# Eleven waits in the transfer queue at the start of a two-layer encoder kernel

## The chip, the cores and the metric

The kernel runs on the eight cores of one Trainium2 chip. Each core runs the same program on its own 64 frames of the prompt and its own stream, and no core waits for another. Each has TensorE (PE in the profile, with its weight loads as PEld), VectorE (DVE), ScalarE (ACT), GpSimd (POOL) and SyncE (SP), and 16 DMA engines. The metric is the device time of the slowest core in microseconds, as the median of several runs.

## The reference

One inference step of a hybrid encoder layer, in float32. Cut to what matters here, for each group of frames x:

```
qkv, a, b, z, q_s, k_s, v_s, q_x, gate_pre = split(x @ w_in)
branch 1: causal depthwise convolution of width 4 and SiLU on q|k|v, then a gated delta rule over chunks of 64
branch 2: sliding-window attention (q_s, k_s, v_s)      branch 3: attention into 256 memory tokens (q_x)
u  = sum over branches of sigmoid(gate_b) * (branch_b @ w_branch[b])
x  = layer_norm(alpha * x + u @ w_o)
y  = layer_norm(alpha * x + relu(x @ w_up)^2 @ w_down)
```

The first things that the kernel computes are the v, q and k columns of `x @ w_in`, and their convolutions.

## The kernel before, in words

Each core holds 528 columns of x (a window of 512 frames and 16 of its stream), transposed to 8 k-tiles of 128 rows. The weights stream through in 142 loads of 128 x 1024 floats (512 KB), in the fixed order of `LOAD_ORDER`: loads 0 to 3 are v, 4 to 7 are q, 8 to 10 the first three of k, then z and so on. `PLAN` gives each load a slot of the ring; the first eight loads (`SLOTS + EARLY_SLOTS` = 3 + 5) go to slots that nothing has used yet.

A product in float32 is made of three rounded ones. ACT rounds a weight load into `ring_high` (`high_words`, L1161), DVE or, for q and z, POOL subtracts that from the load into `ring_low` (L1426, L1058), and TensorE multiplies high by high, high by low and low by high. x is split in the same way, piece by piece.

x comes in six pieces (`X_CHUNKS`): pieces 0, 1, 4 and 5 hold one k-tile (264 KB), pieces 2 and 3 hold two (528 KB). Load 0 comes in two halves of 256 KB, each right behind a piece of x. All of these, and all the loads, are issued by SP, whose instructions run in order; a wait there holds up everything behind it. SP issues the pieces of x, the halves and loads 1 to 7 with no wait. From load 8 on, a load waits until TensorE has used the load that was in its slot: load 8 for kv job 0, load 9 for kv job 1, and so on.

TensorE starts with `first_kv_job` (kv job 0: v, channels 0), which takes x as it comes, then `kv_job` 1 to 3 on loads 1 to 3, the q job on loads 4 to 7, kv job 4 on load 8 (the first of k), and so on. ACT evacuates each kv job into `kv_padded` (L1176 to L1178), DVE convolves it (`taps`, L1452 to L1455) and ACT applies SiLU. ACT's and DVE's own order is written out by hand. Before it waits for a job, each first does its share of the weight loads ahead:

```
def result(stage, i=0, more=AHEAD):
    high_words(ahead(stage, i, more))
    act.wait_ge(*done(stage, i))
    return ps[BANK[stage, i]]
```

With `AHEAD` = 4, `result("kv", 0)` casts every load up to load 4 before the evacuation of kv job 0; `result("kv", 1)` goes up to load 5, and so on. `high_words` waits for each load with `arrived(n)`. DVE does the low part of load 8 behind the convolution of kv job 3.

POOL loads two small tensors of convolution taps at the start. It then waits for the last piece of x, issues nine transfers of parameters (`params`, 0.8 MB together, L1043), and does the low parts of loads 4 to 7.

Of the kernel before, what the change touches and what calls it, by code (L numbers as in the profile page):

```python
# [44 lines left out]
SLOTS, EARLY_SLOTS, X_SLOTS, PAD_SLOTS, U_SLOTS, M_SLOTS, LATE_SLOTS = 3, 5, 4, 1, 4, 3, 2  # L45

X_CHUNKS = (0, 1, 2, 4, 6, 7)
FIRST_PARTS = {0: 0, 2: 1}
HIGHS = 5
AHEAD = 4  # L50
LOW_AHEAD = 3
# [130 lines left out]
def build(nc, xT, x_own, memT, w_all, w_ab, conv_w, conv_s, dt_b, a_log, norm_w, sinks_p, sinks_s, ln, s0,  # L182
          ckT, cv, cmkT, cmv, consts, win_mask,
          o_y, o_ps, o_pconv, o_pk, o_pv, o_pmk, o_pmv, o_ss, o_sconv, o_skT, o_sv):
    with ExitStack() as ctx:
# [4 lines left out]
        def sem(name):  # L190
            if name not in semaphores:
                semaphores[name] = ctx.enter_context(nc.semaphore(name))
            return semaphores[name]
# [3 lines left out]
        def said_by(name, n=1):  # L197

            for once, names in (("act_once", ACT_ONCE), ("dve_once", DVE_ONCE)):
                if name in names:  # L200
                    return sem(once), names.index(name) + 1
            return sem(name), n
# [10 lines left out]
        def new(name, cols, at=None, dtype=F32):  # L213

            if at is None:
                at = top[0]
                top[0] += -(-cols // 8) * 8
                assert base + 4 * top[0] <= nc.sbuf_usable_end, (name, top[0])
            return nc.alloc_sbuf_tensor_at(name, [P, cols], dtype, offset=base + 4 * at)[:, :]
# [119 lines left out]
        ring_low = [new(f"ring_low{i}", LOAD, at, F32R) for i, at in enumerate(ring_at)]  # L339
        ring_high = [new(f"ring_high{i}", LOAD, dtype=F32R) for i in range(HIGHS)]  # L340
        assert base + 4 * top[0] <= nc.sbuf_usable_end, top[0]
# [44 lines left out]
        def first_half(part):  # L386
            return slice(part * LOAD // 2, (part + 1) * LOAD // 2)

        def arrived(n):

            return sem(f"w_in{PLAN[n][0]}"), 16 * (PLAN[n][1] - (PLAN[n][0] == 0))
# [19 lines left out]
        def low_ready(n):  # L411

            if low_on_pool(n):
                return sem("w_low_pool"), POOL_LOWS.index(n) + 1
            return sem("w_low"), DVE_LOWS.index(n) + 1

        def done(stage, i=0):

            return (sem("once_mm"), ONCE[stage]) if stage in ONCE else (sem(f"{stage}_mm"), i + 1)
# [3 lines left out]
        def _(pe):  # L423
# [17 lines left out]
            def weights(name, i):  # L441
# [6 lines left out]
                pe.wait_ge(*low_ready(n))  # L448
                return ring_high[SPLIT_AT[n] % HIGHS], ring_low[PLAN[n][0]]

# [519 lines left out]
        @block.sync  # L970
        def _(sp):
            def load(n):
                slot, turn = PLAN[n]
                if turn > 1:

                    name, count = freed[TURNS[slot][turn - 2]]
                    sp.wait_ge(sem(name), count)
                if n == FIRST_X:

                    sp.wait_ge(*done("vs"))  # L980
                    sp.wait_ge(*said_by("own_kept"))
                if n == FIRST_U:

                    sp.wait_ge(*done("wt", LAST))
                if n == FIRST_LATE:

                    sp.wait_ge(*done("oi"))
                if n == DIAG_IN:

                    sp.wait_ge(sem("kk_out"), NT)  # L990
                    for b, t0, t1, e in DIAG_RUNS:
                        rows, dst = slice(BLK * b, BLK * b + BLK), diag_n[H * e:H * (e + t1 - t0), :]
                        sp.dma_start(dst.rearrange("r (i j) -> i r j", i=BLK), N20[rows, H * t0:H * t1, rows]  # L993
                                     ).then_inc(sem("diag_st"), 16)
                if n == DIAG_IN + 1:

                    sp.wait_ge(sem("diag_st"), 16 * len(DIAG_RUNS))
                    sp.wait_ge(sem("sub_set"), 2)
                    sp.dma_start(subN_flat[0:SUBP, :], diag_n.rearrange("(p g) x -> p (g x)", g=2)).then_inc(sem("diag_in"), 16)
                if n == FIRST_PAD:  # L1000

                    sp.wait_ge(sem("diag_t_st"), 16)
                if n == FIRST_M:

                    sp.wait_ge(*done("oms"))
                    sp.wait_ge(sem("out_st"), 16 * 11)
                if n == LOAD_AT["wo", 0]:

                    sp.dma_start(x1[0:OWN, :], x_own).then_inc(sem("ln1_in"), 16)
                    for j in range(2):  # L1010
                        sp.dma_start(lnr[0:OWN, j, :], ln[j:j + 1, :].to_broadcast([OWN, DM])).then_inc(sem("ln1_in"), 16)
                if n == LOAD_AT["up", 24]:

                    sp.wait_ge(sem("x1_out"), 2)
                    for j in range(2):
                        sp.dma_start(lnr[0:OWN, j, :], ln[2 + j:3 + j, :].to_broadcast([OWN, DM])).then_inc(sem("ln2_in"), 16)
                sp.dma_start(ring[slot], w_all[n]).then_inc(sem(f"w_in{slot}"), 16)

            for j, c in enumerate(x_chunks):
                sp.dma_start(x_flat[:, c], xT[:, c]).then_inc(sem(f"x{j}_in"), 16)  # L1020
                if j in FIRST_PARTS:
                    part = first_half(FIRST_PARTS[j])
                    sp.dma_start(ring[0][:, part], w_all[0][:, part]).then_inc(sem(f"first{FIRST_PARTS[j]}_in"), 16)
            for n in range(1, len(LOAD_ORDER)):
                load(n)

            for dst, src, ready, count in ((o_ps, S_flat, "s_out", NBLK), (o_ss, S0_flat, "ss_out", 1)):
                sp.wait_ge(sem(ready), count)
                sp.dma_start(dst, src).then_inc(sem("state_st"), 16)
            for half in range(2):  # L1030
                c = slice(512 * half, 512 * half + 512)
                sp.wait_ge(sem("y_out"), half + 1)
                sp.dma_start(o_y[:, c], x1[0:OWN, c]).then_inc(sem("y_st"), 16)

            sp.wait_ge(sem("y_st"), 16 * 2)
            sp.wait_ge(sem("state_st"), 16 * 2)
            sp.wait_ge(sem("out_st"), 16 * 11)
# [3 lines left out]
        def _(pool):  # L1041
# [10 lines left out]
            def low_words(last):  # L1052

                for n in lows:
                    slot, high = PLAN[n][0], SPLIT_AT[n]

                    pool.wait_ge(sem("w_high"), high + 1)
                    pool.tensor_tensor(ring_low[slot], ring[slot], ring_high[high % HIGHS], ALU.subtract  # L1058
                                       ).then_inc(sem("w_low_pool"), 1)
# [80 lines left out]
        def _(act):  # L1140
# [10 lines left out]
            def high_words(count):  # L1151

                while taken[0] < min(count, len(SPLIT)):
                    m, n = taken[0], SPLIT[taken[0]]
                    taken[0] += 1
                    act.wait_ge(*arrived(n))
                    if m >= HIGHS:

                        name, turn = freed[SPLIT[m - HIGHS]]
                        act.wait_ge(sem(name), turn)  # L1160
                    act.copy(ring_high[m % HIGHS], ring[PLAN[n][0]]).then_inc(sem("w_high"), 1)  # L1161

# [22 lines left out]
            for j, c in enumerate(x_chunks):  # L1185
                act.wait_ge(sem(f"x{j}_in"), 16)
                act.copy(xp_flat[0][:, c], x_flat[:, c]).then_inc(sem("x_high"), 1)
                if j in FIRST_PARTS:
                    part = first_half(FIRST_PARTS[j])
                    act.wait_ge(sem(f"first{FIRST_PARTS[j]}_in"), 16)  # L1190
                    inst = act.copy(ring_high[0][:, part], ring[0][:, part])
# [651 lines left out]
```

## Time and profile before

| what | value |
|---|---|
| time, median of 3 runs | 408.36 us (407.97 to 410.31) |
| the profiled execution's own time | 410.49 us |
| its span (slowest core, core 3) | 408.6 us |
| spans of the other cores | 401.2 to 404.7 us |
| mean granted TensorE clock, core 3 | 0.960 of full speed |
| busy shares on core 3 | PE 93%, DVE 72%, ACT 55%, POOL 14% |
| mean transfer rate on core 3 | 205 GB/s |

The profile is one execution, recorded on every core. The span runs from the first to the last instruction of a core; the time has a little around it. A chain of work that ended last is followed back from the end, at each step to what released it, so the shares in it are shares of the end. The granted clock is what TensorE got, 1.00 for 2.4 GHz and 0.50 for 1.2 GHz. In the view of transfers, the time of a transfer runs from its issue to the landing of its last part.

### The profile page before, as it was taken

What the parts mean: (1) busy time and instruction counts of PE and PEld (TensorE: products, weight loads), DVE (VectorE), ACT (ScalarE), POOL (GpSimd) and SP (SyncE); (2) the same over time, 40 slices, a digit from 0 to 9 for tenths busy, and PEclk for the clock granted to TensorE, in tenths of its full rate; (3) what the DMA queues carried; (4) which work ended last, traced back from release to release, by engine and by line L of the source; (5) the groups of instructions that cost most, each with busy time, mean ns of one, the idle gap of its engine ahead of it and who ended that gap; (6) DMA issues with size and microseconds to landing.
All of it is one profiled execution on the core that took longest, in us unless ns stands there. A gap on an engine that the chain in (4) does not pass through costs nothing.

```text
span 408.6 us, 5883 instructions; the slowest of 8 cores (401.2 to 408.6 us)
## 1 busy us (share of the span) xinstructions
PE 381.0 (93%) x2235; PEld 286.0 (70%) x2235; DVE 292.5 (72%) x403; ACT 223.6 (55%) x368; POOL 58.2 (14%) x76
## 2 busy tenths in 40 slices
PE   6999799999999999999989999997798999999992
PEld 4898698786854987779878666665465666666661
DVE  2669968426466994283735878689886999998974
ACT  3554530359823933916442765545445888887750
POOL 2444743030352054000000000000000000000000
PEclk9799899999999889999969999999898999999998
DMA  7983821008727658553150699988583999999931
GB/s 205 345 228 141 247 70 45 2 4 245 267 69 219 208 150 241 200 174 115 53 201 8 207 300 322 288 300 283 197 269 131 296 321 319 351 348 323 340 146 32
DMA packets 26553, 83.85 MB, mean 205 GB/s; under 512 B 5491, under 2 KB 5731, under 8 KB 26397
## 3 DMA queue, kind: packets, MB, share of 16 engines
q1 hardware_dynamic: 24749, 79.38, 59.9%
q0 software_dynamic: 1776, 4.09, 3.9%
q8 instruction: 18, 0.29, 0.3%
q14 instruction: 10, 0.08, 0.1%
HBM read 82.03 MB, written 1.55 MB: 205 GB/s over the span
## 4 chain that ended last, share of the span: by engine, by line
PE 67%; DVE 15%; DMA 6%; ACT 4%; issue 4%; SPq 3%; DVEq 0%
PE psum L475 46%; PE psum L607 8%; DMA ring<-w_all 4%; DVE ring_low L1426 3%; DVE conv_acc L1454 2%; PE psum L884 2%; PE psum L868 2%; DVE sub_terms L1556 2%; PE psum L649 1%; PE psum L488 1%; DMA sub_n<-diag_n 1%; DVE sub_t L1557 1%; SPq L1020 1%; DVE conv_acc L1452 1%; SPq L993 1%
## 5 line engine op out<-in xcount | busy, mean ns | idle before, releaser
L1161 ACT CAST ring_high<-ring 128x1024 fp32r<-128x1024 f32 x131 | 135.6, 1053 | 60.3 <-PE psum L475 40.2
L1426 DVE TENSOR_TENSOR ring_low<-ring,ring_high 128x1024 fp32r<-128x1024 f32 x121 | 144.7, 1236 | 12.8 <-ACT ring_high L1161 11.6
L475 PE MATMUL psum<-x_parts_high,ring_high 128*128 128x264 f32 x112 | 32.8, 292 | 3.3 <-DVE ring_low L1426 2.9
L475 PE MATMUL psum<-x_parts_high,ring_low 128*128 128x264 f32 x112 | 32.5, 290 | 0.0
L475 PE MATMUL psum<-x_parts_low,ring_high 128*128 128x264 f32 x112 | 32.4, 290 | 0.0
L1058 POOL TENSOR_TENSOR ring_low<-ring,ring_high 128x1024 fp32r<-128x1024 f32 x10 | 25.5, 2551 | 31.6 <-ACT ring_high L1161 31.5
L475 PE MATMUL psum<-ring_high,x_T_high 128*80 128x512 f32 x64 | 26.0, 407 | 0.4 <-DVE x_T_low L1439 0.4
L475 PE MATMUL psum<-ring_low,x_T_high 128*80 128x512 f32 x64 | 25.8, 403 | 0.0
L475 PE MATMUL psum<-ring_high,x_T_low 128*80 128x512 f32 x64 | 25.7, 402 | 0.0
L475 PE MATMUL psum<-ring_high,hidden_T_high 128*80 128x512 f32 x64 | 25.2, 394 | 0.0
L475 PE MATMUL psum<-ring_low,hidden_T_high 128*80 128x512 f32 x64 | 25.1, 392 | 0.0
L475 PE MATMUL psum<-ring_high,hidden_T_low 128*80 128x512 f32 x64 | 25.1, 392 | 0.0
L475 PEld LDWEIGHTS psum<-x_parts_high,ring_high 128*128 128x128 f32 x112 | 21.8, 195 | 3.8 <-DVE ring_low L1426 3.4
L475 PEld LDWEIGHTS psum<-x_parts_low,ring_high 128*128 128x128 f32 x112 | 21.8, 195 | 0.0
L475 PEld LDWEIGHTS psum<-x_parts_high,ring_low 128*128 128x128 f32 x112 | 21.7, 194 | 0.0
L475 PE MATMUL psum<-ring_high,x_own_high 128*80 128x512 f32 x48 | 19.9, 414 | 0.0
L475 PE MATMUL psum<-ring_high,x_own_low 128*80 128x512 f32 x48 | 18.9, 394 | 0.0
L475 PE MATMUL psum<-ring_low,x_own_high 128*80 128x512 f32 x48 | 18.9, 393 | 0.0
L1452 DVE TENSOR_SCALAR conv_acc<-kv_padded,conv_taps 128x531 f32<-128x531 f32 x8 | 5.5, 689 | 15.6 <-ACT kv_padded L1178 15.4
L1176 ACT COPY kv_padded<-psum 128x264 f32<-128x264 f32 x8 | 3.0, 376 | 24.8 <-PE psum L475 24.8
L1454 DVE SCALAR_TENSOR_TENSOR conv_acc<-kv_padded,conv_taps,conv_acc 128x531 f32<-128x531 f32 x16 | 14.4, 898 | 0.6
L524 PE MATMUL psum<-still 128*128 128x256 f32 x42 | 13.5, 464 | 0.9 <-DVE still L1406 0.9
(410 smaller groups left out, 816.2 us busy)
## 6 DMA issues: line engine op xcount, KB each, us to landing
ring<-w_all SPq DMA_DIRECT2D x141, 512.0 KB, 8.9
ln_rows<-ln SPq DMA_DIRECT2D x4, 320.0 KB, 9.2
x_window<-xT SPq DMA_DIRECT2D x4, 264.0 KB, 8.3
x_window<-xT SPq DMA_DIRECT2D x2, 528.0 KB, 8.8
mem_T<-memT POOLq DMA_DIRECT2D x1, 1024.0 KB, 10.5
ring<-w_all SPq DMA_DIRECT2D x2, 256.0 KB, 6.2
cst<-consts POOLq DMA_DIRECT2D x1, 512.0 KB, 8.2
cache_mem_k_T<-cmkT POOLq DMA_DIRECT2D x1, 512.0 KB, 6.4
```

What stands on the lines that cost most here:

```text
L475: mm = pe.matmul(out, stands[x], moves[w], start=start and n == 0, stop=stop and n == 2)
L488: mm = pe.matmul(ps[b][0:rows, :], lhsT(k), w[:, c], start=k == 0, stop=k == ksteps - 1)
L524: pe.matmul(ps[bank][:, 0:256], still.to_broadcast([P, P]), still.to_broadcast([P, 256]), start=True, stop=True)
L607: mm = pe.matmul(b[0:rows, h, 0:cols], lhsT(h), rhs(h), start=True, stop=True)
L868: mm = pe.matmul(b[rows, h, :], WT[:, t, h, rows], S[:, h, :], start=True, stop=True)
L884: mm = pe.matmul(b[:, h, :], KD[rows, t, h, :], UV[rows, t, h, :], start=True, stop=True)
L1058: pool.tensor_tensor(ring_low[slot], ring[slot], ring_high[high % HIGHS], ALU.subtract).then_inc(sem("w_low_pool"), 1)
L1161: act.copy(ring_high[m % HIGHS], ring[PLAN[n][0]]).then_inc(sem("w_high"), 1)
L1426: dve.tensor_tensor(ring_low[slot], ring[slot], ring_high[m % HIGHS], ALU.subtract).then_inc(sem("w_low"), 1)
L1452: then_wait(dve.tensor_scalar(dst, src[:, 0:n], tap[:, 0:1], None, ALU.mult))
L1454: then_wait(dve.scalar_tensor_tensor(dst, src[:, w:w + n], tap[:, w:w + 1], dst, ALU.mult, ALU.add))
L1556: then_wait(dve.tensor_tensor(terms, row, subT[0:SUBP, :, 0:i, 0:i], ALU.mult))
```

## The change

Nothing is moved or taken out; SP gets eleven waits. Pieces 2, 3, 4 and 5 of x wait for the landing of piece 0, piece 1, piece 2 and the second half of load 0. Load 1 waits for piece 3, load 2 for piece 5, and each of loads 3 to 7 for the load two before it. The halves of load 0 have no wait of their own: the second follows piece 2. From load 8 on all is as it was.

```diff
+X_BEHIND = {2: "x0_in", 3: "x1_in", 4: "x2_in", 5: "first1_in"}
...
             for j, c in enumerate(x_chunks):
+                if j in X_BEHIND:
+                    sp.wait_ge(sem(X_BEHIND[j]), 16)
                 sp.dma_start(x_flat[:, c], xT[:, c]).then_inc(sem(f"x{j}_in"), 16)
                 if j in FIRST_PARTS:
                     part = first_half(FIRST_PARTS[j])
                     sp.dma_start(ring[0][:, part], w_all[0][:, part]).then_inc(sem(f"first{FIRST_PARTS[j]}_in"), 16)
             for n in range(1, len(LOAD_ORDER)):
+                if n == 1:
+                    sp.wait_ge(sem("x3_in"), 16)
+                if n == 2:
+                    sp.wait_ge(sem("x5_in"), 16)
+                if 2 < n < SLOTS + EARLY_SLOTS:
+                    sp.wait_ge(*arrived(n - 2))
                 load(n)
```

## Rows read from the trace of the kernel before

**Rows 1.** Chain that ended last, core 3, first 60 us: start, us, what

```profile
8.40 15.55 DMA ring<-w_all
...
24.93 0.37 ACT kv_padded L1176
...
25.76 2.06 DVE conv_acc L1452
...
44.97 1.15 DVE ring_low L1426
...
46.16 7.60 PE psum L475 x48
...
54.05 5.96 PE psum L475 x49
```

**Rows 2.** Timeline of ACT, core 3: start, us; in brackets idle before, releaser

```profile
3.80 0.63 ACT L1187 CAST x_parts_high<-x_window 128x528 fp32r<-128x528 f32 x1 [1.78 <-DMA x_window<-xT]
8.67 0.63 ACT L1187 CAST x_parts_high<-x_window 128x528 fp32r<-128x528 f32 x1 [2.77 <-DMA x_window<-xT]
...
15.40 0.63 ACT L1187 CAST x_parts_high<-x_window 128x528 fp32r<-128x528 f32 x1 [1.33 <-DMA x_window<-xT]
17.48 1.05 ACT L1161 CAST ring_high<-ring 128x1024 fp32r<-128x1024 f32 x1 [1.45 <-DMA ring<-w_all]
...
23.98 1.05 ACT L1161 CAST ring_high<-ring 128x1024 fp32r<-128x1024 f32 x1 [2.30 <-DMA ring<-w_all]
```

**Rows 3.** Timelines of ACT and PE: two rows of core 0, two of core 5

```profile
21.81 1.05 ACT L1161 CAST ring_high<-ring 128x1024 fp32r<-128x1024 f32 x1 [1.30 <-DMA ring<-w_all]
...
44.17 0.39 PE L475 MATMUL psum<-x_parts_high,ring_high 128*128 128x264 f32 x1 [0.55 <-DVE ring_low L1426]
...
24.39 1.05 ACT L1161 CAST ring_high<-ring 128x1024 fp32r<-128x1024 f32 x1 [3.17 <-DMA ring<-w_all]
...
46.57 0.39 PE L475 MATMUL psum<-x_parts_high,ring_high 128*128 128x264 f32 x1 [2.43 <-DVE ring_low L1426]
```

**Rows 4.** Timeline of PE, core 3: first matmuls of kv job 1 and kv job 4

```profile
20.07 0.28 PE L475 MATMUL psum<-x_parts_high,ring_high 128*128 128x264 f32 x1
...
46.16 0.39 PE L475 MATMUL psum<-x_parts_high,ring_high 128*128 128x264 f32 x1 [2.91 <-DVE ring_low L1426]
```

**Rows 5.** Transfers, core 3: piece 0, half 0, half 1 (last column us to landing)

```profile
x_window<-xT SPq DMA_DIRECT2D x1, 264.0 KB, 3.0
...
ring<-w_all SPq DMA_DIRECT2D x1, 256.0 KB, 4.1
...
ring<-w_all SPq DMA_DIRECT2D x1, 256.0 KB, 8.3
```

**Rows 6.** Loads issued at 172-197, 280-291, 206.35 and 39-43.5 us, core 3

```profile
ring<-w_all SPq DMA_DIRECT2D x7, 512.0 KB, 3.3
...
ring<-w_all SPq DMA_DIRECT2D x6, 512.0 KB, 4.4
...
ring<-w_all SPq DMA_DIRECT2D x1, 512.0 KB, 5.2
...
ring<-w_all SPq DMA_DIRECT2D x4, 512.0 KB, 7.0
```

**Rows 7.** Busy time by stretch, core 3; last three: granted clock, DMA share, GB/s

```profile
15.00:22.00 7.00, 7.00 (x51) 6.78 (x50) 3.90 (x5) 3.78 (x4) 4.74 (x9) 0.92 1.00 336
22.00:33.00 11.00, 11.00 (x94) 11.00 (x93) 8.03 (x7) 5.33 (x12) 4.87 (x2) 1.00 0.77 200
280.00:292.00 12.00, 8.64 (x41) 5.07 (x39) 11.40 (x14) 6.89 (x8) 0.00 (x0) 1.00 0.72 228
46.90:50.30 3.40, 3.40 (x18) 3.40 (x17) 3.40 (x2) 1.08 (x2) 3.40 (x2) 0.50 0.95 286
```

**Rows 8.** Timeline of POOL, core 3: the first of the nine parameter transfers

```profile
15.66 0.53 POOL L1043 DMA_DIRECT2D cst<-consts  x1 [7.83 <-DMA x_window<-xT]
```

## The prediction

> **What bounds the kernel now.** I read the spans and clocks of the cores first: core 3 is the slowest, at 408.6 us. Then the chain of work that ended last, in its first 60 us [rows 1]. It runs from SP through one transfer, issued at 8.40 us and under way for 15.55 us. That is load 4, the first quarter of q, found by counting: SP's queue holds six pieces of x, two halves of load 0 and then loads 1, 2, 3 and 4. Next comes the evacuation of kv job 0 on ACT (24.93), the convolution on DVE (25.76), and 20.40 us after that start, at 46.16, TensorE's kv job 4. The last link in front of it is DVE's low part of load 8 (44.97).
>
> Why load 4 holds up job 0 is seen on ACT [rows 2]. `result("kv", 0)` first rounds the weights up to four loads ahead, so the cast of load 4 at 23.98, 2.30 us of waiting for DMA, stands ahead of the evacuation, though TensorE had left kv job 0 by 20.07 [rows 4]. Other cores show the same: on core 0 that cast starts at 21.81 and kv job 4 at 44.17, on core 5 at 24.39 and 46.57 [rows 3]. The distances are 22.36 and 22.18 us, on core 3 22.18. So **kv job 4 starts 22.2 us after load 4 lands**, over landings 2.6 us apart, and this is the lever of the change. TensorE waits at that point, 2.91 us on core 3, 0.55 on core 0, 2.43 on core 5 [rows 3, 4].
>
> Now the landings. Piece 0 of x, alone at first, took 3.0 us from issue; half 0 of load 0 took 4.1; half 1, issued at 2.60 behind four other SP transfers, took 8.3 and so landed at 10.9 [rows 5]. Piece 1 was issued at about 1.7 and only cast at 8.67, piece 5 at 15.40 [rows 2]. Everything is in the queue by 10.5 us, and the engines move 336 GB/s from 15 to 22 us, at a share of 1.00. But from 22 to 33 us it is 200 GB/s at 0.77 [rows 7], although loads 4 to 7 were issued long ago: I read this as some of the sixteen engines having run dry while others still owe their part, since a load counts as landed only when all have.
>
> **The change part by part.** Instructions stay the same and in the same order; 11 waits are added on SP. Nothing else is issued by SP, so what is queued behind a wait is only the next transfers: x pieces and loads 1 to 7, then load 8 (free since kv job 0) and later ones. ACT waits for all of them; POOL waits for piece 5 before it issues its nine parameter transfers, at 15.66 now [rows 8]. Two chains form. One goes piece 1, piece 3, load 1, load 3, load 5, load 7; the other piece 0, then piece 2 and half 1 together, piece 5, load 2, load 4, load 6. By my count three transfers are under way among the x pieces and two among the loads.
>
> The prices of 512 KB come from later in the trace [rows 6]. Seven loads issued one by one took a median of 3.3 us, six with two or three under way 4.4, four that shared the engines with POOL's transfers 7.0. The first of a burst of four took 5.2.
>
> Along the second chain, in us:
> - Piece 0 lands at 3.8 as now [rows 2]. Piece 2 (528 KB) follows at once at 4.4: 8.2. Half 1 behind it, half as large, adds some 0.8: 9.0. Bounds: 7.8 by the lone price, 10.9 as now.
> - Piece 5, 264 KB, between 3.0 and 4.1 [rows 5], I take 3.5: 12.5. Bounds 10.8 and 15.0.
> - Load 2 at 4.4: 16.9. Bounds, at 3.3 and 5.2: 14.1 and 20.2.
> - Load 4: POOL's parameters, issued from piece 5's landing, now fall beside it, so I take a value between 4.4 and 7.0, nearer to the first because the four loads of the 7.0 had more of their own kind in front of them: 5.3. It lands at **22.2**. Bounds, at 3.3 and 7.0: 17.4 and 27.2.
>
> Against 23.98 that is 1.8 us earlier on core 3; against cores 0 and 5 it is 0.4 later and 2.2 earlier. On the path: all of it, since kv job 4 starts 22.2 us after. What comes earlier elsewhere is worth nothing by itself. Piece 3 lands near 10 instead of 12.4, load 1 near 14.4 instead of 17.5; with its cast (1.05) and low part (1.23, the size of the 1.15 in [rows 1]) TensorE can begin kv job 1 at about 16.8 instead of 20.07 [rows 4]. It then reaches the end of q 3.3 us earlier too and waits longer for DVE. This is also the cap on the gain: TensorE was ready for kv job 4 at 43.25 (46.16 less 2.91), would be at 40.0, so the most that can come off core 3 is 6.2 us, whatever the landings. Loads 5 to 8 hold nobody: ACT now casts load 6 only after convolution 0.
>
> Cost of the longer wait: after its 2.91 us core 3 ran at a granted clock of 0.50, that is 1.2 GHz, from 46.9 to 50.3 [rows 7], and kv job 4 took 7.60 us where the next one took 5.96 [rows 1]: 1.64 us. By the sum TensorE's idle time there grows by 3.3 − 1.8 = 1.5 us on every core. Core 3 already pays this price; for the others I take between nothing and 1.64. Core 5 waited 2.43 us and shows no such stretch, so some of them will pay. They have room: the next slowest core is at 404.7, 3.9 us below core 3. The SP waits themselves cost a semaphore each, hidden behind transfers that are under way.
>
> After kv job 4 nothing is tied to absolute time: the ring and all later transfers wait on the use of earlier loads, so a shift there is a shift of the end.
>
> **The sum.** The profiled execution took 410.49 us, 1.9 more than its span and 2.1 more than the median of 408.36, so core 3 is a somewhat slow specimen. 410.49 − 1.8 is 408.7; the same step on the median is 408.36 − 1.8 = **406.6 us**.
>
> **The rivals.**
> *No gain in the landing.* The lag may belong to the slow engines and not to the crowd: then they have as much to carry as before and load 4 lands at 23 to 24. The share of 0.77 in [rows 7] speaks for it, the 5.2 against 3.3 us for the first of a burst [rows 6] against it, since there later transfers slowed an earlier one. Or the landing gains and the clock takes it back. Either way 408.4, within 0.5.
> The Trainium skill, "DMA: Bandwidth & Descriptors", section "Queues, rings and completion order", says that each engine takes the descriptors of one ring in order. By that rule alone an earlier transfer loses nothing to later ones on its queue, and holding them back returns nothing: 408.4. The burst row disagrees as far as it goes, so I give this less than the forecast.
>
> *A larger gain.* If loads under way in pairs cost what lone ones do, load 4 lands at 17.4 and the cap decides: 6.2 us on core 3, but some clock loss on all, so 403.5 or so. For it: the window from 280 to 292 us moved only 228 GB/s [rows 7], so its loads were held up by something other than a full pipe. Against: eight cores start together here.
>
> *Slower.* Two loads under way do not fill the engines: 228 GB/s against the 336 that the open queue reaches. If POOL's transfers take their share too, as in the 7.0 us row, load 4 lands at 26 to 27: kv job 4 starts 2 to 3 us later, the cores that had no half clock gain one, and the time is 411. It decides from a landing later than 24 us.
>
> **How the numbers follow.** Forecast (0.5 to 4 us off) 0.46; no gain 0.28; larger gain 0.13; slower 0.13. One per cent, 4.1 us, is about what this kernel's measurement can tell from no change. Over 1% faster needs the larger gain and a little of the forecast's edge: 0.14. Over 1% slower is the worst part of the last rival: 0.06. Same: 0.80. The range leaves a tenth at each end: 403.6, which takes in most of the larger gain, to 411.0, the slower case.
>
> **What would show it.** In the changed kernel's trace: piece 1 cast by about 6 us instead of 8.67; piece 5 at 12 to 13; load 4's cast at 21 to 23 on all cores with less spread than 21.8 to 24.4; the first convolution 1.8 us after that cast and kv job 4 22.2 us after it; TensorE's wait there longer than now; POOL's parameters issued from 12.5. I am wrong if load 4 lands after 24, if the 22.2 us do not hold (another link takes over between), or if the half clock spreads to the slowest core and costs more than the landing gives.

## Result: 415.15 us, slower by 1.6%

The changed kernel took 415.15 us, the median of 4 runs (412.63 to 416.63), against 408.49 (407.97 to 410.31, 4 runs) before: a ratio of 1.0159, with a 95% interval of 1.0111 to 1.0207. The forecast was 406.6, with 411.0 as the upper end of the range. The profiled execution took 416.63 us. In most executions of the experiments below one die ran at a lower granted clock, so there the landings and the start of kv job 4 are compared, and spans only of cores with a mean granted clock over 0.955.

The spans and clocks in the changed kernel. All cores are longer, not one:

```profile
core 0: 410.2 us, clock 0.963
...
core 3: 410.6 us, clock 0.962
core 4: 409.9 us, clock 0.969
core 5: 414.8 us, clock 0.963
```

The mean span of the eight cores went from 404.2 to 411.4 us, by 7.2. The chain that ended last on the slowest core, core 5, in its first 60 us (start, us, what; "..." marks lines left out), answers to [rows 1]:

```profile
0.75 2.96 DMA x_window<-xT
...
4.09 6.01 DMA ring<-w_all
...
10.12 4.28 DMA x_window<-xT
...
14.42 7.95 DMA ring<-w_all
...
22.38 8.08 DMA ring<-w_all
...
31.44 0.37 ACT kv_padded L1185
...
32.27 2.05 DVE conv_acc L1461
...
51.39 1.14 DVE ring_low L1435
...
52.58 7.50 PE psum L476 x47
```

This is the second chain of the prediction, link by link: piece 0, half 1, piece 5, load 2, load 4, then the evacuation of kv job 0, the convolution, kv job 4. Where one long transfer stood before, five stand in a row, each issued by the landing of the one ahead; load 4 lands at 30.46 us.

ACT on core 3, against [rows 2], shows the same landings at the casts (start, us; in brackets the idle time before):

```profile
6.75 0.63 ACT L1196 CAST x_parts_high<-x_window 128x528 fp32r<-128x528 f32 x1 [1.33 <-DMA x_window<-xT]
...
14.70 0.64 ACT L1196 CAST x_parts_high<-x_window 128x528 fp32r<-128x528 f32 x1 [0.15 <-DMA x_window<-xT]
17.24 1.05 ACT L1170 CAST ring_high<-ring 128x1024 fp32r<-128x1024 f32 x1 [1.89 <-DMA ring<-w_all]
22.14 1.05 ACT L1170 CAST ring_high<-ring 128x1024 fp32r<-128x1024 f32 x1 [3.85 <-DMA ring<-w_all]
25.13 1.05 ACT L1170 CAST ring_high<-ring 128x1024 fp32r<-128x1024 f32 x1 [1.94 <-DMA ring<-w_all]
28.21 1.05 ACT L1170 CAST ring_high<-ring 128x1024 fp32r<-128x1024 f32 x1 [2.02 <-DMA ring<-w_all]
```

Piece 1 comes 1.92 us earlier than before (8.67 there), piece 5 0.70 earlier, load 1 0.24, and then load 4 is 4.23 us later (23.98 there). The ground is lost between load 1 and load 4.

The stretches of core 3, in the form of [rows 7] (the last three columns: granted clock, DMA share, GB/s), of before for the first line, of the changed kernel for the three after it:

```profile
7.00:15.00 8.00, 5.45 (x22) 4.32 (x21) 3.99 (x5) 3.83 (x5) 0.46 (x3) 0.65 1.00 332
```

```profile
7.00:15.00 8.00, 4.12 (x20) 3.52 (x20) 4.24 (x5) 3.98 (x6) 0.46 (x4) 0.75 0.89 236
15.00:22.00 7.00, 7.00 (x44) 6.71 (x43) 2.22 (x3) 1.39 (x2) 4.71 (x9) 0.79 0.97 249
22.00:33.00 11.00, 11.00 (x93) 11.00 (x92) 5.42 (x4) 6.62 (x11) 3.66 (x2) 1.00 0.77 215
```

From 7 to 15 us the engines now move 236 GB/s in place of 332, from 15 to 22 us 249 in place of 336: over these 15 us 1.4 MB less (8 x 96 + 7 x 87 KB), the size of more than two and a half loads. From 22 to 33 us, where the loads held back could have gained, the share is 0.77, as before.

POOL on core 3, against [rows 8], begins the parameters a little earlier, since piece 5 lands earlier:

```profile
14.97 0.53 POOL L1052 DMA_DIRECT2D cst<-consts  x1 [7.54 <-DMA x_window<-xT]
```

On TensorE of core 5, against [rows 3, 4], there are now three waits before and at kv job 4 (in brackets, us and what ended it), and a stretch at half clock behind them:

```profile
41.13 0.47 PE L476 MATMUL psum<-ring_high,x_parts_high 128*83 128x512 f32 x1 [2.17 <-ACT kv_padded L1187]
...
47.91 0.46 PE L476 MATMUL psum<-ring_high,x_parts_high 128*83 128x512 f32 x1 [2.40 <-POOL ring_low L1067]
...
52.58 0.39 PE L476 MATMUL psum<-x_parts_high,ring_high 128*128 128x264 f32 x1 [3.05 <-DVE ring_low L1435]
```

```profile
53.00:56.40 3.40, 3.40 (x18) 3.40 (x17) 3.40 (x2) 1.40 (x2) 3.34 (x2) 0.50 0.13 48
```

Before, core 5 had one wait of 2.43 us there and no half clock. By the clock records one core of eight had a stretch at half clock between 30 and 60 us before, and all eight have at least one now.

### The profile page after: what moved, and what is told of

Same layout as the page of the kernel before. It is cut to its first block, busy times and chain, and to the rows that moved or that the text cites. A ratio compares the mean times of both kernels' runs of the same rounds, so it can differ in the third digit from the quotient of the medians.

```text
span 414.8 us, 5883 instructions; the slowest of 8 cores (409.9 to 414.8 us)
## 1 busy us (share of the span) xinstructions
PE 381.6 (92%) x2235; PEld 284.7 (69%) x2235; DVE 292.3 (70%) x403; ACT 223.3 (54%) x368; POOL 58.2 (14%) x76
## 4 chain that ended last, share of the span: by engine, by line
PE 71%; DVE 12%; DMA 7%; ACT 6%; issue 4%; DVEq 0%; SPq 0%
PE psum L476 47%; PE psum L608 8%; DMA ring<-w_all 5%; PE psum L489 4%; DVE conv_acc L1463 2%; DVE ring_low L1435 2%; PE psum L885 2%; PE psum L869 2%; DMA x_window<-xT 2%; PE psum L650 1%; ACT k_rest L1294 1%; PE psum L614 1%; DVE conv_acc L1461 1%; DVE off_T L1554 1%; DVE conv_acc L1464 1%
## 5 line engine op out<-in xcount | busy, mean ns | idle before, releaser
L1435 DVE TENSOR_TENSOR ring_low<-ring,ring_high 128x1024 fp32r<-128x1024 f32 x121 | 144.6, 1235 | 20.8 <-ACT ring_high L1170 19.7
L476 PE MATMUL psum<-x_parts_high,ring_low 128*128 128x264 f32 x112 | 32.5, 290 | 0.0
L476 PEld LDWEIGHTS psum<-x_parts_high,ring_high 128*128 128x128 f32 x112 | 21.9, 195 | 5.9 <-DVE ring_low L1435 5.4
L476 PE MATMUL psum<-ring_high,x_T_low 128*80 128x512 f32 x64 | 25.7, 402 | 0.0
L476 PE MATMUL psum<-ring_high,hidden_T_high 128*80 128x512 f32 x64 | 25.2, 394 | 0.0
L476 PEld LDWEIGHTS psum<-x_parts_low,ring_high 128*128 128x128 f32 x112 | 21.9, 195 | 0.0
L489 PE MATMUL psum<-ring,x_own_kept 128*80 128x512 f32 x32 | 15.9, 648 | 0.0
L1463 DVE SCALAR_TENSOR_TENSOR conv_acc<-kv_padded,conv_taps,conv_acc 128x531 f32<-128x531 f32 x16 | 14.4, 898 | 0.6
## 6 DMA issues: line engine op xcount, KB each, us to landing
mem_T<-memT POOLq DMA_DIRECT2D x1, 1024.0 KB, 11.4
```

What stands on the lines that cost most here:

```text
L476: mm = pe.matmul(out, stands[x], moves[w], start=start and n == 0, stop=stop and n == 2)
L489: mm = pe.matmul(ps[b][0:rows, :], lhsT(k), w[:, c], start=k == 0, stop=k == ksteps - 1)
L1435: dve.tensor_tensor(ring_low[slot], ring[slot], ring_high[m % HIGHS], ALU.subtract).then_inc(sem("w_low"), 1)
L1463: then_wait(dve.scalar_tensor_tensor(dst, src[:, w:w + n], tap[:, w:w + 1], dst, ALU.mult, ALU.add))
```

## The experiments

Landings below are means over the eight cores of each trace, in us from the start of the core; "span" is the mean over the cores that count by the bound above, from all executions of that kernel, with their number (the changed kernel's are from the first chip, all others from the chips of the experiments).

| kernel | half 1 | piece 5 | load 2 | load 4 | last parameter | kv job 4 | span (cores) |
|---|---|---|---|---|---|---|---|
| before | 11.4 | 15.2 | 18.4 | 22.9 | 31.8 | 45.2 | 403.0 (150) |
| changed | 10.2 | 14.6 | 21.9 | 28.4 | 27.3 | 50.6 | 410.5 (32) |
| e1_params_late | 10.3 | 14.7 | 19.7 | 25.0 | 40.4 | 50.7 | 410.4 (39) |
| e2_before_params_late | 11.3 | 15.1 | 18.4 | 21.5 | 32.5 | 45.5 | 404.1 (22) |
| e3_x_waits_only | 9.9 | 15.3 | 18.8 | 23.4 | 32.0 | 45.7 | 405.7 (26) |
| e4_load_waits_only | 11.2 | 13.9 | 21.6 | 27.7 | 26.2 | 49.8 | 409.9 (6) |
| e5_four_loads | 10.0 | 14.5 | 20.8 | 27.7 | 31.7 | 50.0 | 410.4 (31) |
| e6_small_late | 9.9 | 14.3 | 21.5 | 26.9 | 40.3 | 51.6 | 410.9 (18) |
| e7_evac_early | 11.1 | 15.0 | 18.1 | 22.1 | 30.9 | 43.5 | 402.2 (30) |
| e8_evac_early_params_2 | 11.3 | 14.8 | 18.3 | 21.2 | 32.1 | 44.0 | 402.4 (28) |
| e9_evac_early_again | 11.1 | 14.9 | 18.0 | 22.0 | 30.7 | 43.5 | 401.8 (34) |
| e10_x_waits_evac_early | 9.9 | 15.3 | 18.6 | 23.2 | 32.7 | 44.4 | 403.2 (32) |
| e11_after_evac_early | 10.0 | 14.3 | 21.3 | 27.6 | 26.6 | 48.7 | 409.0 (30) |
| e12_four_loads_params_late | 9.9 | 14.3 | 19.8 | 23.4 | 36.3 | 47.5 | 407.6 (14) |
| e13_no_cap | 10.0 | 14.2 | 21.3 | 28.8 | 31.1 | 50.9 | 411.2 (14) |
| e14_cap_only | 11.2 | 14.6 | 17.4 | 26.6 | 27.2 | 48.8 | 408.7 (22) |
| e15_no_cap_params_late | 10.0 | 14.2 | 20.1 | 23.5 | 36.4 | 47.5 | 407.5 (14) |
| e16_before_params_early | 11.3 | 14.9 | 20.1 | 27.3 | 28.0 | 49.4 | 408.9 (16) |

### Waits or parameters: e1_params_late, e2_before_params_late

The changed kernel, and the kernel before, with POOL's parameters held behind load 4 instead of piece 5:

```diff
-            pool.wait_ge(sem(f"x{len(x_chunks) - 1}_in"), 16)
+            pool.wait_ge(*arrived(4))
```

> The changed kernel, but POOL issues its nine parameter transfers only when load 4 has landed, not when x has. Theory A (two loads under way are slow because the parameters share the engines with them): loads 2 and 4 take about 4.4 us each instead of 8, load 4 lands near 23.4, kv job 4 starts near 45.6 and the time is 408 to 410. Theory B (two loads under way are too few by themselves): they still take 7 to 8 us, load 4 lands at 28 to 30, the time is 413 to 415.

> The kernel before with the same later parameters. Theory A: load 4 loses the company of the first parameter transfer and lands 0 to 2 us earlier, at about 22; the time is 406.5 to 408.5. Theory B: the parameters do not matter to a full queue, no change, 408.5.

With the two kernels these make a square for load 4: 22.9 and 21.5 us (parameters early, late) without the waits, 28.4 and 25.0 with them. The waits alone cost 3.5 us, and the parameters cost 1.4 in the open queue and 3.4 in the held one. So both take part in the landing of load 4, which came between the two theories of e1, and in e2 about where theory A had it.

The time followed neither: e1 took 416.20 to 417.22 us in the three executions in which all eight cores count, no better than the changed kernel, where theory A had 408 to 410. kv job 4 came 25.7 us behind load 4 in e1 and 24.1 in e2, not 22.1. On all cores of e2 and on four of e1 (24.0) the convolution stood still on DVE, as told under the hardware below. On the other four cores of e1 (26.5 to 27.9) the late parameters themselves lie on the path: ACT rounds `w_ab`, one of the nine, ahead of evacuating kv job 3, and waits for them. Core 4 (start, us; in brackets the wait):

```profile
43.04 0.24 ACT L1207 CAST w_ab_high<-w_ab 128x64 fp32r<-128x64 f32 x1 [2.30 <-DMA window_mask<-win_mask]
```

### Which waits: e3_x_waits_only, e4_load_waits_only

The waits on the pieces of x alone, and those on the loads alone:

```diff
+                if j in X_BEHIND:
+                    sp.wait_ge(sem(X_BEHIND[j]), 16)
```

```diff
+                if n == 1:
+                    sp.wait_ge(sem("x3_in"), 16)
+                if n == 2:
+                    sp.wait_ge(sem("x5_in"), 16)
+                if 2 < n < SLOTS + EARLY_SLOTS:
+                    sp.wait_ge(*arrived(n - 2))
```

> Only the four waits between pieces of x; loads 1 to 7 follow piece 5 with no wait. Theory A: the loads are deep in the queue before the parameters come, load 4 lands at 22 to 24, the time is 407 to 409.5. Theory C (the waits of x lose the time, since the engines move 219 instead of 332 GB/s from 7 to 15 us): load 4 lands at 26 or later, the time is 411 to 413.

> Only the waits of loads 1 to 7; x is issued at once as before. Theory A: the parameters meet loads 2 to 4 again, load 4 lands at 27 to 29, the time is 412 to 415. Theory C: load 4 lands at 23 to 24, the time is 408 to 409.5.

The waits on x move load 4 by 0.5 us, those on the loads by 4.8; both landings came as theory A had them. The waits on x do what they are for on one transfer: half 1 lands 1.5 us earlier. Piece 5 does not. In e3, as in the changed kernel, core 3 moves less from 7 to 15 us, but it is back at 308 GB/s right behind:

```profile
7.00:15.00 8.00, 4.19 (x22) 3.75 (x22) 4.20 (x5) 3.44 (x5) 0.16 (x2) 0.86 0.84 226
15.00:22.00 7.00, 6.39 (x43) 5.88 (x43) 2.52 (x4) 2.86 (x4) 4.74 (x9) 0.92 1.01 308
```

So the first lull alone is not what makes load 4 late. The span of e3 is 2.7 us longer than before, and its one execution in which all eight cores count took 410.74 us (forecast 407 to 409.5), though kv job 4 starts only 0.5 later; where the rest comes from was not tried.

### How deep, and which parameters: e5_four_loads, e6_small_late

Four loads under way in place of two; and, in the changed kernel, seven of the nine parameter transfers (all but the first two, the large ones) held behind load 4:

```diff
-                if 2 < n < SLOTS + EARLY_SLOTS:
-                    sp.wait_ge(*arrived(n - 2))
+                if 4 < n < SLOTS + EARLY_SLOTS:
+                    sp.wait_ge(*arrived(n - 4))
```

```diff
-            for dst, src in params:
+            for j, (dst, src) in enumerate(params):
+                if j == 2:
+                    pool.wait_ge(*arrived(4))
                 load(dst, src, "par_in")
```

> The changed kernel with up to four loads under way: loads 3 and 4 follow load 2 with no wait, loads 5 to 7 wait for the load four before. Theory A' (the parameters overtake whatever is not yet in the queue): loads 3 and 4 are in the queue before the parameters, load 4 lands at 23 to 24.5, kv job 4 starts at 45 to 47, the time is within 1 per cent of before. Theory B (holding back costs as such): load 4 at 26 or later, 1 per cent slower.

> The changed kernel, but of the nine parameter transfers only the two large ones (640 KB together) go when x has landed, the seven small ones (0.2 MB) when load 4 has. If bytes hold the loads up, load 4 still lands at 27 to 28; if it is the small transfers one after the other, it lands at 25 to 26.

Twice the depth wins back only 0.7 us of 5.5 with the parameters where they are, as theory B had it. The seven small transfers account for 1.5 of the 3.4 us that holding all nine gives; load 4 came between the two forecasts, and that settles nothing between the bytes of the transfers and their number. kv job 4 gained nothing in e6: it starts at 51.6 us, 24.1 or more behind load 4 on every core.

### Without the depth, without the late issue: e13_no_cap, e14_cap_only

The changed kernel with the waits of loads 3 to 8 taken out, so that from load 2 on the queue is open; and the kernel before with only these waits put in:

```diff
-                if 2 < n < SLOTS + EARLY_SLOTS:
-                    sp.wait_ge(*arrived(n - 2))
```

```diff
+                if 2 < n < SLOTS + EARLY_SLOTS:
+                    sp.wait_ge(*arrived(n - 2))
```

> The changed kernel without the waits of loads 3 to 8 on the load two ahead of them; the pieces of x and loads 1 and 2 wait as in the change. From load 2 on the queue is open again, at about 14.6 us. Theory (what is not through when the parameters start pays for it, whatever the depth; the ground is lost by the late issue of loads 1 and 2): load 4 lands at 26 to 28 us, as with four under way (27.7), and kv job 4 starts at 48.5 to 50. Rival (it is the depth that costs): load 4 lands at 23 to 24.5 us and kv job 4 starts near 46, within 1 us of before.

> The kernel before, with the waits of loads 3 to 8 on the load two ahead alone; the pieces of x and loads 1 and 2 are queued at once. Loads 1 and 2 should land at 16.8 and 18.4 us as before, so that load 3 is issued at about 17 and load 4 at about 18.5, against 19 and 22 in the changed kernel. Theory (the late issue of loads 1 and 2 is what costs): load 4 lands at 24 to 25.5 us and kv job 4 at 46 to 47.5. Rival (the depth costs): load 4 at 26 to 28 us, kv job 4 at 48.5 to 50.

Here my theory of the late issue fell as it stood. The late issue of loads 1 and 2, together with the waits on x, gives the whole loss without the depth (28.8, later than the theory's 26 to 28), but the depth of two by itself gives 3.7 us of it too (26.6, as the rival had it), and all together no more (28.4). What they share is when loads 3 and 4 are issued: at 14.6 and 15.1 us in e13 and at 16.1 and 17.4 in e14, means over the cores, against 14.5 and 14.9 for the first parameter. They have hardly begun when the parameters start to move.

### The parameters against the loads: e12_four_loads_params_late, e15_no_cap_params_late, e16_before_params_early

The first two are e5 and e13 with the parameters held behind load 4 (the edit of e1). The third is the kernel before with nothing on SP, and the parameters let go five microseconds earlier:

```diff
-            pool.wait_ge(sem(f"x{len(x_chunks) - 1}_in"), 16)
+            pool.wait_ge(sem("x2_in"), 16)
```

> The changed kernel with four loads under way instead of two, and with the parameter transfers held until load 4 has landed. With two under way and late parameters load 4 landed at 25.0 us, in the open queue with late parameters at 21.5. If the depth of two is what costs there, load 4 lands at 22 to 23 us; if it is that loads 1 and 2 are issued late (behind pieces 3 and 5 of x), so that the engines have idled between 10 and 18 us already, it stays at 24 to 25.

> The run without the depth waits once more (pieces of x and loads 1 and 2 wait as in the change, no other load does), with the parameter transfers held until load 4 has landed. Theory (a load that is not through when the parameters start is carried along with them, and neither wait costs much by itself): load 2 lands near 19.5 us and the next two 1.5 to 2 us apart behind it, load 4 at 22.5 to 23.5 us against 28.8 with the parameters at their old place. Rival (the late issue itself costs, by engines that stood idle before): load 4 at 25 us or later.

> The kernel before with no wait on the Sync engine, and the parameter transfers let go when piece 2 of x has landed (about 10 us) instead of piece 5 (15.2). Theory (what counts is which loads are through when the parameters start): with an open queue and no transfer held back, load 4 still lands late, at 25.5 to 28 us, and kv job 4 starts at 47.5 to 50. Rival (the waits on the Sync engine are what costs, the parameters only add their bytes): load 4 stays within 1 us of 22.9.

Casts of loads 1 to 4 on ACT of core 3. The late issue with the parameters at their place (e13), then with late parameters (e15), then the open queue with early ones (e16):

```profile
17.01 1.05 ACT L1168 CAST ring_high<-ring 128x1024 fp32r<-128x1024 f32 x1 [2.15 <-DMA ring<-w_all]
22.21 1.05 ACT L1168 CAST ring_high<-ring 128x1024 fp32r<-128x1024 f32 x1 [4.16 <-DMA ring<-w_all]
24.54 1.05 ACT L1168 CAST ring_high<-ring 128x1024 fp32r<-128x1024 f32 x1 [1.28 <-DMA ring<-w_all]
27.64 1.05 ACT L1168 CAST ring_high<-ring 128x1024 fp32r<-128x1024 f32 x1 [2.05 <-DMA ring<-w_all]
```

```profile
16.93 1.05 ACT L1168 CAST ring_high<-ring 128x1024 fp32r<-128x1024 f32 x1 [1.45 <-DMA ring<-w_all]
20.58 1.05 ACT L1168 CAST ring_high<-ring 128x1024 fp32r<-128x1024 f32 x1 [2.60 <-DMA ring<-w_all]
22.30 1.05 ACT L1168 CAST ring_high<-ring 128x1024 fp32r<-128x1024 f32 x1 [0.68 <-DMA ring<-w_all]
24.68 1.05 ACT L1168 CAST ring_high<-ring 128x1024 fp32r<-128x1024 f32 x1 [1.32 <-DMA ring<-w_all]
```

```profile
16.40 1.05 ACT L1161 CAST ring_high<-ring 128x1024 fp32r<-128x1024 f32 x1 [1.31 <-DMA ring<-w_all]
18.72 1.05 ACT L1161 CAST ring_high<-ring 128x1024 fp32r<-128x1024 f32 x1 [1.27 <-DMA ring<-w_all]
24.48 1.05 ACT L1161 CAST ring_high<-ring 128x1024 fp32r<-128x1024 f32 x1 [4.71 <-DMA ring<-w_all]
27.75 1.05 ACT L1161 CAST ring_high<-ring 128x1024 fp32r<-128x1024 f32 x1 [2.22 <-DMA ring<-w_all]
```

e12 fell between its two forecasts (23.4). Both of the others came out by the theory. Late parameters bring e13's load 4 from 28.8 to 23.5 us. And with no wait on SP at all, parameters five microseconds earlier put load 4 at 27.3 and kv job 4 at 49.4; e16 took 414.16 us, a ratio to before of 1.0146 (1.0074 to 1.0218), which is the loss of the change by another road. With late parameters two, four or unlimited loads under way give 25.0, 23.4 and 23.5, the open queue from the start 21.5: so of the 3.5 us that the waits cost there, 2.0 are the late issue and 1.5 the depth of two.

What POOL's queue takes, the nine parameters and the two small tensors of taps, is in the view of transfers from 0 to 38 us (queue, packets, MB, share of 16 engines). Of core 3, first the changed kernel, then e13 and e16:

```profile
q0 software_dynamic: 496, 0.90, 10.1%
```

```profile
q0 software_dynamic: 496, 0.90, 9.4%
```

```profile
q0 software_dynamic: 496, 0.90, 14.5%
```

That is 3.8, 3.6 and 5.5 us of every engine (38 us times the share), and load 4, which stood behind the parameters, came 3.4 (changed against e1), 5.3 (e13 against e15) and 5.8 us (e16 against e2) later than with these out of the way. The sizes are alike but do not match run by run: e13 loses more than that share, and the kernel before, with 14.2%, lost 1.4. That the parameters cost load 4 these microseconds is shown by moving them; whether by their bytes, by their number or by the traffic of all eight cores together is not.

### Load 4 off the path: e7 to e11

The kernel before with ACT casting three loads, not four, ahead of evacuating kv job 0 (e7, e9):

```diff
-                a = result("kv", i)
+                a = result("kv", i, 3 if i == 0 else AHEAD)
```

> The kernel before, but ahead of the evacuation of kv job 0 ACT casts three loads ahead and not four. If load 4 holds up kv job 4 only through ACT's order, kv job 4 starts 22 us after load 3's landing at the earliest and when TensorE is ready at the latest, 1 to 2.5 us earlier than before, and the time is 0.5 to 2 us less. If load 4 acts by another way as well (q on POOL), no change.

> The kernel before, with ScalarE casting three loads and not four ahead of evacuating kv job 0; no wait of the change is in it. Theory (the change lost because the 22.2 us between load 4's landing and kv job 4 were in front of everything): taking load 4 off that path without touching a transfer should give what the change was forecast to give. kv job 4 at 43 to 44 us on every core (45.2 before), the time 1 to 3 us below the kernel before (ratio 0.992 to 0.998). Rival (what is gained in the first 45 us is lost again behind it, in q or at the rings): kv job 4 earlier, but the time within 0.5 us of before.

kv job 4 starts at 43.5 us in both, 1.7 earlier, about what the change was forecast to bring, without touching a transfer. The spans are 0.8 and 1.2 us shorter than before (403.0), under the 1% that can be told apart, so a gain in time is not shown. The one execution of e7 in which all eight cores count took 406.36 us, those of before beside the experiments 407.24 to 409.39; no interval settles it.

e8 adds parameters held behind load 2, e10 the waits on x, and e11 is the changed kernel with the same edit:

> The same, and POOL issues the parameters when load 2 has landed instead of all of x (about 3 us later). Loads 3 to 7 then meet less of them: load 4 lands at 21 to 22 and load 7 at 27 to 29, and kv job 4 starts as early as in the run beside it or up to 1 us earlier; the time is 1 to 3 us less than before.

> The earlier evacuation together with the waits on the pieces of x alone. With load 4 off the path, the halves of the first weight and the last piece of x are what kv jobs 0 to 3 wait for. If the waits on x are worth what they moved in the run with them alone (half 1 some 1.4 us earlier, piece 5 unchanged), kv job 4 starts between the run with the early evacuation alone (43.5) and 1 us ahead of it, and the time is 0 to 1 us below it. Rival (the landing of piece 5 decides, and the waits don't move it): no difference from the early evacuation alone.

> The changed kernel, with ScalarE casting three loads ahead of evacuating kv job 0. Theory (the changed kernel waits for load 4, and through nothing else): kv job 4 follows load 3 instead, which landed 2 to 3 us ahead of load 4 (25.9 against 28.4 us on the mean of the cores), so it starts at 47.5 to 48.5 us instead of 50.6, and the time falls by 2 to 3 us against the changed kernel, to 412 to 413, still above before. Rival (TensorE is starved by the loads as a whole, which come 3 us apart, so that load 4 is waited for as a weight by its own job): kv job 4 stays within 0.7 us of 50.6.

e8 (one such execution, 405.16 us) brings load 4 another 0.9 us forward and kv job 4 0.5 back: with load 4 off the path its earlier landing brought nothing. e10 missed: kv job 4 is 0.9 us later than in e7. On core 3 the chain that ended last passes through load 5, which lands at 29.0 us and holds up the evacuation of kv job 1, where `result("kv", 1)` casts up to load 5 first; its mean landing is 26.6 us, 25.2 in e7. So there too it is a load that comes later, not x. In e11 kv job 4 starts 1.9 us earlier than in the changed kernel, at 48.7 (forecast 47.5 to 48.5), and one execution took 413.99 us (forecast 412 to 413); the rest of the delay is that of load 3, which lies in the same parameters.

## Why the prediction was wrong

**The lever held in the changed kernel.** kv job 4 starts 22.1 us after load 4 lands on every core of the changed kernel (22.1 to 22.2; 22.2 was used), over landings from 27.6 to 30.5.

**The prices of the second chain failed, those of loads 2 and 4 above all.** Forecast and mean of the cores: half 1 at 9.0, was 10.2. Piece 5 took 4.4 us after it, 3.5 was used. Load 2 took 7.3, 4.4 was used and the bound was 5.2. Load 4 took 6.5, 5.3 was used, within its bounds of 3.3 and 7.0. The four misses, 1.2, 0.9, 2.9 and 1.2, make up the 6.2 us between 22.2 and 28.4. The largest was a slip in the order of events: I set the parameters beside load 4 alone, but load 2 is issued by the same landing of piece 5 as they are (14.42 and 14.69 us on core 5). With the parameters out of the way (e1) load 2 took 5.0 us and load 4 5.3, so their company is 2.3 of the 7.3 us of load 2. The row of 7.0 us in [rows 6], which shared the engines with POOL's transfers, was the one near both loads (7.3 and 6.5); the other prices came without that company. The first two misses, 2.1 us together, come before the parameters start and are the price of x under the waits. The first chain missed too: piece 3 landed at 12.4 us (near 10 was forecast) and load 1 at 17.2 (14.4), so TensorE did not get its earlier start.

**The reading of the share was wrong.** The 0.77 from 22 to 33 us [rows 7] was read as engines left idle by a crowd that fewer transfers would spare. It is 0.77 again with two under way, while the 15 us before it, full until then, fell from 332 and 336 GB/s to 236 and 249.

**What follows kv job 4** was taken as a plain shift; the half clock was named, at up to 1.64 us, but put at nothing in the sum. Span less start of kv job 4 went from 359.1 to 360.9, 1.8 us more. The clock records hold most of it. Between kv job 4 and 130 us the stretches below full clock, each counted as its length times the clock that is missing, come to 0.9 us on the mean core before and 2.7 now; behind 130 us they come to 0.4 less than before. The one right at kv job 4 is only part of this: on core 0 it lies from 45.1 to 48.5 us, ahead of kv job 4. Another near 111 us shows on all eight cores (near 105 on two before); why it is there now was not tried. 5.4 us at kv job 4 and 1.8 behind it are the 7.2 of the span.

**The rivals.** "Slower" was the right mechanism, its deciding point (a landing later than 24 us) was passed on every core, and its price was too low: load 4 at 26 to 27 and 411 us, where 28.4 and 415 came. I gave it 0.13, because the row of 7.0 us was set down as that of loads with more in front of them. "No gain" had load 4 at 23 to 24 and missed as the forecast did. Beside it stood the rule of the Trainium skill, "DMA: Bandwidth & Descriptors", section "Queues, rings and completion order", that each engine takes the descriptors of one ring in order. For the loads no run speaks against it: none in which loads were held back had an earlier load 4 than the kernel without that. For x one may: in e3 half 1 has the same transfers of its queue ahead of it as before and still lands at 9.9 instead of 11.4 us. But in e3 all eight cores held back their later transfers, so it is not shown that those of its own queue had slowed it. "A larger gain" needed loads in pairs at the lone price of 3.3; they cost 6.5 to 7.3.

## What to carry to other kernels

Before transfers are held back, look at what other queues issue in the same microseconds: here the loads that had hardly begun when POOL's transfers started were the ones that came late, whether they had been held back (the changed kernel, e13, e14) or the other queue had been let go early (e16), and this decided more than how many were under way. Price a transfer by rows with the same company, not by lone ones of another stage. Before the other queue is held back in turn, ask who waits for it: in e1 that became the path on half the cores. Where one landing holds up a chain only because its consumer stands in a queue ahead of other work, moving the consumer brought kv job 4 forward here, which moving the transfers did not.

## What the runs showed of the hardware

A DVE instruction can stand still for as long as POOL computes. In e15, where POOL issues its parameters late and then has three low parts to make at once, the first step of a convolution on DVE of core 3 took 7.95 us, where the same step took 0.48 at another time. The rows are of DVE, then of POOL (start, us):

```profile
29.30 7.95 DVE L1459 TENSOR_SCALAR conv_acc<-kv_padded,conv_taps 128x531 f32<-128x531 f32 x1
...
44.44 0.48 DVE L1459 TENSOR_SCALAR conv_acc<-kv_padded,conv_taps 128x531 f32<-128x531 f32 x1
```

```profile
29.80 7.15 POOL L1065 TENSOR_TENSOR ring_low<-ring,ring_high 128x1024 fp32r<-128x1024 f32 x3
```

DVE ends at 37.25 us, 0.30 after POOL. The Trainium skill, "SBUF — State Buffer", section "SBUF: two separate sides", says that the port pair which the two share goes to whichever instruction starts first, for the whole of that instruction, while the other is blocked. The rows agree in that DVE ends only when POOL is done. But DVE's row starts 0.50 us ahead of POOL's and lasts through three POOL instructions, so they do not show which of the two had the pair first. The same step took 7.92 to 7.96 us on the cores of e1, which holds its parameters as late. I take it for the reason why kv job 4 came 24.0 us after load 4 in e15, not 22.1, and so why late parameters won less than the landing shows; moving the low parts off POOL was not tried.
